# Modulation products from unsplit fp32 weights in column groups, remote tokens in place and in pairs, and a ring of six weight slots

## What was changed

- The mod steps leave the list. The shift and scale columns of `w_ada` come as 16 units of their own, each with 2 of 8 feature tiles for 256 shift and 256 scale columns, so that four units (a "pair") complete the modulation of two feature tiles. They have buffers of their own (`mod_a`, `mod_b`, in the place where remote tokens come later), 16 loads without a wait. They are not split: TensorE multiplies fp32 `csil` (128x32, two columns in use) by the fp32 unit, each feature tile in one of four column groups of 32; `sum_parts` adds the four groups in the product that turns the rows.
- The own tokens (272) are one unit, squared by ScalarE and added up by VectorE; they are modulated, split and used by the first q step two feature tiles at a time, as each pair is done.
- The context chunk is unit 1. The 14 remote chunks go in pairs (units 2 to 8), one pair every 9/4 steps, loaded straight to their place (`hrem_raw`) without `xt`, and modulated in twos and fours (up to 128x512 at once).
- The ring has six slots until the kv stage and five behind it; splits run one unit further ahead.
- All loads of x and all spills are issued by SyncE, in one order with the weights.

The core of the diff:

```diff
+NU = 2 + REM // 2
+PAIRS = KT // 2
+PER_PAIR = 4
+MOD_UNITS = PAIRS * PER_PAIR
...
-RING = 5
+RING = 6
+MOD_LATE = 12
...
-    order = [("mod", j) for j in range(4)] + [("q", j) for j in range(4)]
+    order = [("q", j) for j in range(4)]
...
+KV_UNITS = STEPS[FIRST["kv"]].units[0]
+SLOT = [n % RING for n in range(KV_UNITS)]
+_kept = [s for s in SLOT[-RING:] if s != RING - 1]
+SLOT += [_kept[n % len(_kept)] for n in range(UNITS - KV_UNITS)]
+BEFORE = [max((m for m in range(n) if SLOT[m] == SLOT[n]), default=None) for n in range(UNITS)]
...
         early = ExitStack()
+        with ExitStack() as st:
+            sb(st, "before_mod", [P, 8 * UNIT])
+            rdiag0 = sb(st, "rdiag0", [P, TOK])
+            mod_rows = sb(st, "mod_rows", [P, 2, 512])
+            wif = sb(st, "wif", [P, KT, N_IF])[:, :, :]
+            sb(st, "after_rows", [P, 2 * UNIT - TOK - 2 * 512 - P])
+            mod_b = sb(st, "mod_b", [P, MOD_UNITS - MOD_LATE, UNIT])
+            sb(st, "first_pair", [P, 2 * UNIT])
+            mod_a = sb(st, "mod_a", [P, MOD_LATE, UNIT])
...
+            rdiag = sb(st, "rdiag", [P, 2, 2 * P])
+            csil = sb(st, "csil", [P, KT, 32])
+            whi_end = sb(st, "whi_end", [P, UNIT], F32R)
+            wraw_end, wlo_end = raw_and_part(st, "wlo_end", [P, UNIT])
...
+        SUMS_AT, ROOTS_AT, SCALED_AT, MODULATED_AT, HIGH_AT, LOW_AT, GATES_AT = ({s: [] for s in range(-1, len(STEPS))} for _ in range(7))
+        STEP_OF = [0, 1] + [3 + (u - 2) * 9 // 4 for u in range(2, NU)]
+        for u in range(1, NU):
+            SUMS_AT[STEP_OF[u]].append(u)
+            ROOTS_AT[STEP_OF[u] + 1].append(u)
+            SCALED_AT[STEP_OF[u] + 2].append(u)
...
+        MODULATED = [(1, 1), (2, 3), (4, 5), (6, 7), (8, 8)]
...
+        for n, (first, last) in enumerate(MODULATED):
+            at = STEP_OF[last] + 3
+            for half in range(2):
+                MODULATED_AT[at + half].append((n, half))
+            chunks = [-1] if n == 0 else list(range(2 * (first - 2), 2 * (last - 1)))
+            for k, c in enumerate(chunks):
+                HIGH_AT[at + 2 + k // 2].append((n, c))
+                LOW_AT[at + 3 + k // 2].append(c)
+            GATES_AT[at + 4 + (len(chunks) - 1) // 2].append(n)
+            GATES_END = at + 4 + (len(chunks) - 1) // 2 + 1
+        GROUPED = [(0, 3, 1)] + [(3 + at, min(4, REM - at), 1 + min(at + 4, REM)) for at in range(0, REM, 4)]
...
+        X_AT = {i: [] for i in range(len(STEPS))}
+        for u in range(3, NU):
+            for k in range(2):
+                X_AT[STEP_OF[u] - 4 + k].append((u, k))
+        def ahead(s):
+            if s.i < FIRST["kv"]:
+                return [2 * s.i + 3, 2 * s.i + 4]
+            if s.i == FIRST["kv"]:
+                return [s.units[-1]]
+            return next_units(s)
...
                 sp.dma_start(cT[:, :, :], c_cols).then_inc(c_loaded, 16)
...
+                load_mod(0)
+                sp.dma_start(cst[:, 0:N_FIRST], consts[:, 0:N_FIRST]).then_inc(const_loaded, 16)
+                sp.dma_start(h_raw(1, 0), x_own).then_inc(x_loaded[0], 16)
+                load_mod(1)
+                sp.dma_start(wif, w_if).then_inc(wif_loaded, 16)
+                load_mod(2)
+                load(0)
+                load_mod(3)
+                load(1)
+                load(2)
+                sp.dma_start(h_raw(1, 1), x_ctx).then_inc(x_loaded[1], 16)
+                load(3)
+                sp.dma_start(cst[:, N_FIRST:], consts[:, N_FIRST:]).then_inc(more_const_loaded, 16)
+                load_x(2, 0)
+                load_x(2, 1)
+                load(4)
+                load(5)
+                sp.wait_ge(m_used, MOD_UNITS)
+                for i in range(FIRST["kv"]):
+                    load(RING + 2 * i)
+                    if i:
+                        spill(STEPS[i - 1])
+                    if RING + 2 * i + 1 < KV_UNITS + RING - 1:
+                        load(RING + 2 * i + 1)
+                    for u, k in X_AT[i]:
+                        load_x(u, k)
+                spill(STEPS[FIRST["kv"] - 1])
+                for n in range(KV_UNITS + RING - 1, UNITS):
+                    load(n)
...
+                    if u == 1:
+                        pool.wait_ge(x_loaded[1], 16)
+                        x, sq = h_raw(1, 1), h_raw(0, 1)
+                        part = [sq[:, 0:n, :] for n in (4, 2, 1)], [sq[:, n:2 * n, :] for n in (4, 2, 1)]
+                    else:
+                        pool.wait_ge(x_loaded[u], 32)
+                        x, sq = (h_raw(r, u).rearrange("p c k t -> p c (k t)") for r in (1, 0))
+                        part = [sq[:, :, 0:n * P] for n in (4, 2, 1)], [sq[:, :, n * P:2 * n * P] for n in (4, 2, 1)]
...
+                power(0)
+                for u in range(1, NU):
+                    tree(u)
                     power(u)
...
+                def mod_products(m):
+                    j, uu = m // PER_PAIR, m % PER_PAIR
+                    pe.wait_ge(m_loaded[m], 16)
+                    if uu == 0 and j >= 2:
+                        pe.wait_ge(rows_taken, j - 1)
+                    for k in range(2):
+                        K = 2 * uu + k
+                        q = 32 * (K % 4)
+                        last = nc.tensor.matmul(blk[1][q:q + 32, j % 2, :], csil[:, K, :], w_mod_at(m)[:, k * 512:(k + 1) * 512],
+                                                start=(K < 4), stop=(K >= 4), tile_position=(0, q))
+                    last.then_inc(m_used, 1)
+                def first_products(s, K):
+                    uu, k = K // 4, K % 4
+                    n = s.units[uu]
+                    for f in range(2):
+                        for q, (l, r) in enumerate(PASSES):
+                            last = nc.tensor.matmul(blk[s.p][:, f, 0:TOK], w_part(l, n)[:, k * DH + f * P:k * DH + (f + 1) * P],
+                                                    hown[r][:, K, 0:TOK], start=(K == 0 and q == 0), stop=(K == KT - 1 and q == 2))
+                    return last
...
                     for n in range(4):
-                        last = nc.tensor.transpose(side[1][:, (4 * j + n) * 4:(4 * j + n + 1) * 4],
-                                                   mod_rows[:, (j % 2) * 512 + n * P:(j % 2) * 512 + (n + 1) * P], ident[0:4, 0:4])
+                        last = nc.tensor.matmul(side[1][:, (4 * j + n) * 2:(4 * j + n + 1) * 2], mod_rows[:, j % 2, n * P:(n + 1) * P],
+                                                sum_parts, start=True, stop=True)
                     last.then_inc(mod_turned, 1)
...
+                pe.wait_ge(c_silu, 1)
+                for m in range(5):
+                    mod_products(m)
+                pe.wait_ge(const_loaded, 16)
+                turn_rows(0)
+                mod_products(5)
+                sum_squares(0)
+                mod_products(6)
+                spread(0)
+                mod_products(7)
+                mod_products(8)
+                turn_rows(1)
+                for m in range(9, 13):
+                    mod_products(m)
+                turn_rows(2)
+                mod_products(13)
+                q0 = STEPS[0]
+                pe.wait_ge(w_split, 1)
+                for K in range(4):
+                    if K % 2 == 0:
+                        pe.wait_ge(pair_ready, K // 2 + 1)
+                    last = first_products(q0, K)
+                last.then_inc(w_used, 1)
+                mod_products(14)
+                mod_products(15)
+                turn_rows(3)
+                pe.wait_ge(w_split, 2)
+                for K in range(4, KT):
+                    if K % 2 == 0:
+                        pe.wait_ge(pair_ready, K // 2 + 1)
+                    last = first_products(q0, K)
+                last.then_inc(w_used, 1)
...
+                take_rows(0)
+                dve.wait_ge(const_loaded, 16)
+                make_mod(0)
+                first_squares()
+                mean_square(0)
+                diagonal(0)
                 dve.wait_ge(wif_hi, 1)
                 nc.vector.tensor_tensor(few_if[1], wif, few_if[0].bitcast(F32), ALU.subtract).then_inc(wif_split, 1)
-                dve.wait_ge(const_loaded, 16)
+                scale(0)
+                modulate_pair(0)
+                take_rows(1)
+                low_pair(0)
+                make_mod(1)
+                modulate_pair(1)
+                low_pair(1)
+                take_rows(2)
+                make_mod(2)
+                modulate_pair(2)
+                split(0)
+                low_pair(2)
+                take_rows(3)
+                make_mod(3)
+                modulate_pair(3)
+                split(1)
+                low_pair(3)
+                split(2)
...
```

More of the change, by code:

```diff
@@ L303, in build @@
         w_loaded = [sem(f"w_loaded{s}") for s in range(RING)]
+        m_loaded = [sem(f"m_loaded{n}") for n in range(MOD_UNITS)]
+        m_used = sem("m_used")
         w_hi, w_split, w_used = sem("w_hi"), sem("w_split"), sem("w_used")
```

(96 more changed lines are left out.)

297 lines of the change are left out of this document (111 added, 186 removed).

## The computation

```python
mod_ctx = silu(c_ctx)[None] @ w_ada + b_ada        # (1, 3*1024)
mod_lat = silu(c) @ w_ada + b_ada
shift, scale, gate = split(mod, 3)
h = rmsnorm(x, norm_g) * (1 + scale[:, None]) + shift[:, None]
p = h @ w_in                                       # q k v o z_a g_if u v_b z_b g_a g_b, 1024 wide each (g_if: 16)
h_a = mlstm_bidir(heads(q), heads(k), heads(v), if_pre, C0, n0, m0, n_chunks)   # 4 heads of 256, chunks of 128
y_a = sigmoid(o) * h_a * silu(z_a)
y_b = u * spatial_gate(v_b, g_sgu, w_s, b_s) * silu(z_b)
merged = sigmoid(g_a) * (y_a @ w_proj_a) + sigmoid(g_b) * (y_b @ w_proj_b)
out = rmsnorm(x + gate[:, None] * (merged @ w_out), norm_f)
```

## Baseline

| | us |
|---|---|
| median of 3 runs | 880.58 |
| lowest, highest run | 877.91, 947.44 |
| span of the profiled execution, slowest core (7) | 877.8 |
| spans of the 8 cores | 869.3 to 877.8 |

### Its profile

One profiled execution on the slowest core, in us unless ns is written; L12 is line 12 of the kernel. 1 busy time (PEld: TensorE's weight loads), 2 busy tenths in 40 slices (PEclk: granted clock), 3 DMA queues, 4 the chain that ended last, 5 costly groups with the idle time before them and its releaser, 6 DMA issues.

```text
span 877.8 us, 13492 instructions; the slowest of 8 cores (869.3 to 877.8 us)
## 1 busy us (share of the span) xinstructions
PE 825.3 (94%) x5018; PEld 748.7 (85%) x5018; DVE 456.9 (52%) x721; ACT 304.0 (35%) x492; POOL 152.4 (17%) x132
## 2 busy tenths in 40 slices
PE   4729999999999999999999999999999999999995
PEld 2529998899999888888888888888999999988995
DVE  3795888888554222322332234223434557668773
ACT  4445676658544111211120112111325332334330
POOL 0665865673000000000000000000010000000011
PEclk8658999999999999999999999999999999999997
DMA  8856775656666000310031002000486532446841
GB/s 235 249 165 166 221 233 171 196 176 204 162 196 214 0 1 1 96 49 1 1 96 48 1 13 84 25 1 24 145 253 202 191 122 90 124 163 204 218 145 75
DMA packets 32815, 108.91 MB, mean 124 GB/s; under 512 B 3676, under 2 KB 5980, under 8 KB 32112
## 3 DMA queue, kind: packets, MB, share of 16 engines
q1 hardware_dynamic: 21888, 77.15, 29.6%
q0 software_dynamic: 3744, 16.36, 5.3%
q10 hardware_dynamic: 7120, 14.55, 5.3%
HBM read 97.15 MB, written 10.90 MB: 123 GB/s over the span
## 4 chain that ended last, share of the span: by engine, by line
PE 77%; DVE 9%; issue 5%; DMA 4%; ACT 3%; POOL 1%; ACTq 0%; DVEq 0%; SPq 0%; POOLq 0%
PE blk L788 35%; PE blk L828 21%; PE blk L804 8%; PE side L899 5%; DMA wlo_raw<-w_units 3%; DVE wlo L1101 3%; ACT whi L580 1%; ACT hrem_raw L597 1%; PE side L872 1%; PE side L939 1%; PE blk L775 1%; DVE hrem_raw L1125 1%; DMA xt<-x_own 1%; PE side L937 1%; PE side L997 1%
## 5 line engine op out<-in xcount | busy, mean ns | idle before, releaser
L788 PE MATMUL blk<-whi,hrem 128*128 128x512 f32 x896 | 280.6, 389 | 0.0
L1101 DVE TENSOR_TENSOR wlo<-wlo_raw,whi 128x1024 fp32r<-128x1024 f32 x142 | 184.7, 1323 | 92.7 <-ACT whi L580 90.2
L828 PE MATMUL blk<-hown,whi 128*128 128x272 f32 (+1 forms) x1024 | 206.6, 298 | 0.0
L788 PEld LDWEIGHTS blk<-whi,hrem 128*128 128x128 f32 x896 | 168.3, 188 | 34.3
L580 ACT ACTIVATE whi<-wlo_raw 128x1024 fp32r<-128x1024 f32 x144 | 147.4, 1052 | 116.6 <-DMA wlo_raw<-w_units 115.5
L788 PE MATMUL blk<-wlo,hrem 128*128 128x512 f32 x448 | 174.5, 389 | 0.0
L828 PEld LDWEIGHTS blk<-hown,whi 128*128 128x128 f32 x1024 | 167.4, 192 | 0.1
L828 PE MATMUL blk<-hown,wlo 128*128 128x272 f32 (+1 forms) x512 | 155.1, 303 | 10.5 <-DVE hown L1145 10.0
L1186 DVE SCALAR_TENSOR_TENSOR kslot<-blk,ew,kslot 128x256 fp32r<-128x256 f32 x56 | 27.1, 483 | 210.4 <-ACT vslot L623 210.4
L621 ACT ACTIVATE kslot<-blk,ew 128x256 fp32r<-128x256 f32 x56 | 26.5, 473 | 252.1 <-PE blk L788 236.8
L828 PEld LDWEIGHTS blk<-hown,wlo 128*128 128x128 f32 x512 | 98.3, 192 | 10.9 <-issue 10.6
(11 more groups left out here) (254 smaller groups left out, 979.9 us busy)
## 6 DMA issues: line engine op xcount, KB each, us to landing
wlo_raw<-w_units SPq DMA_DIRECT2D x144, 512.0 KB, 4.4
xt<-x_rem ACTq DMA_DIRECT2D x14, 512.0 KB, 5.0
own_d<-stage ACTq DMA_DIRECT2D x20, 272.0 KB, 3.9
run_state<-state POOLq DMA_DIRECT2D x4, 514.0 KB, 5.8
state_d<-run_state POOLq DMA_DIRECT2D x4, 514.0 KB, 4.1
Sh<-state_d POOLq DMA_DIRECT2D x4, 514.0 KB, 4.9
state_out<-Sh POOLq DMA_DIRECT2D x4, 514.0 KB, 5.8
uz<-own_d POOLq DMA_DIRECT2D x1, 1088.0 KB, 15.3
```

Source lines behind the costliest of these rows:

```text
L788: last = nc.tensor.matmul(b[:, c, :], hrem[l][:, 2 * s.g + c, K, :], wring[r][:, slot_of(n), k * 512:(k + 1) * 512], start=(K == 0 and q = ...
L828: last = nc.tensor.matmul(b[:, f, 0:hi - lo], wring[l][:, slot_of(n), k * DH + f * P:k * DH + (f + 1) * P], src[r][:, K, lo:hi], start=(K ...
L1101: nc.vector.tensor_tensor(wring[1][:, slot_of(n), :], wraw[:, slot_of(n), :], wring[0][:, slot_of(n), :].bitcast(F32), ALU.subtract).then_ ...
```

## Forecast, written ahead of the run

The prediction took the start as bound by modulation DMA, then a serial tail, with TensorE nearly always busy afterwards. Gaining 20 to 23 us there, less 2 to 4, gave 19 us gain: 861.5 us, range 852 to 874.

## Timing with the edit

New time over old: 1.0138, so slower.

| | before | after |
|---|---|---|
| median us | 880.66 (4 runs, 877.91 to 947.44) | 890.16 (4 runs, 888.84 to 891.57) |
| ratio of the times, 95% interval | | 1.0138 (1.012 to 1.0156) |
| span of the profiled execution, slowest core | 877.8 (core 7) | 889.8 (core 2) |

A forecast was written before the change was run, and what follows sets the result against it.

The forecast's parts named there:

- The start: Ahead of q 0's end: q 0 ends at 50 to 53 us against 73.4, so 20 to 23 us gained.
- TensorE busy nearly all the time behind the start: From the first projection block to the end: whatever the start loses or saves moves the end almost one to one.
- The 28 steps keep their work: Before the key-value stage: work unchanged, 2 to 4 us taken back for q 1 to q 3 weights and GpSimd's paired trees.
- The last modulation unit lands at 40 to 43 us: Start, DMA: some 10.4 MB at 260 to 280 GB/s from 3 us on land by then.
- TensorE can keep up with unsplit fp32 products: Modulation at the start: 32 products of 512 columns need some 33 us at full clock, less if column groups overlap.
- The serial tail: Between last modulation landing and q 0: 17.8 us shrinks to one pair's tail, about a third, 6 to 7 us.
- The way to the other side: In most of the 28 steps: in-order DMA and full VectorE stall TensorE over 1.4 us each, about 900 us; slower, chance 0.05.

## Looking back

### Why the prediction was wrong

**Forecast and outcome.** The prediction said 861.5 us (852 to 874), 19 us less than before. Measured were 890.16 us against 880.66, 1.4% slower. Two terms failed. The start was to save 20 to 23 us and saved 3.8; the steps between the first projection step (q 0) and the key-value stage were to cost 2 to 4 us and cost 12.9. The first is the larger miss, the second makes the kernel slower than before.

**The main cause** of the slower time is the order of GpSimd's work for the remote tokens, now in pairs. For each pair GpSimd makes a tree (squares 3.6 us, three sums 6.3) and, from its total, the inverse root; VectorE puts the roots on two diagonals, which TensorE needs to spread them. The next tree starts straight behind a root. Its first instruction, 3.59 us long, holds up VectorE's two diagonals: 3.67 us for both where they take 0.48 when GpSimd waits for them, and TensorE stands still behind them, four times, 14.1 us in all. Behind this lies a second limit: root, diagonals and next tree must fit into hardly more than two steps of 6.4 us (13.2 us from a root's start to the tree's end where the tree waits for the diagonals). In the change TensorE waited only 0.8 us for a tree, but with the tree held back until the diagonals were made it waited 4.4 us, and 3.4 once for the scaling, and with shorter instructions 10.9.

With the remote trees left out the kernel took 867.4 us, ratio 0.9871, and the stretch from the end of q 0 to the key-value stage 192.6 us instead of 216.1 (203.2 before the change): the trees cost 23.5 us of it. With all work kept, but each tree made ahead of the root before it and loads earlier to match, the kernel took 874.6 us, ratio 0.9951 (0.9933 to 0.9969) against 1.0138 for the change: 1.8% less by the two ratios, and faster than before. Holding the tree back behind the diagonals alone gave ratio 1.010, shorter instructions alone 1.0107. How much of the last kernel's gain is the order and how much the earlier loads was not taken apart; in the change GpSimd's squares waited only 2.1 us in all for tokens.

The Trainium skill, page "SBUF — State Buffer", section "Who interferes with whom", states that VectorE and GpSimd share one pair of ports as an exclusive lock: a VectorE operation in a two-port mode, which `tensor_scalar` can enter, contends with GpSimd, and the one that issued first keeps the pair for its whole instruction. By the same section a VectorE operation with two inputs in SBUF contends with a GpSimd instruction that reads SBUF, and one with at most one input there, outside those modes, does not contend. This case agrees: the diagonals (`tensor_scalar`) ended with GpSimd's instruction (3.67 us against 0.48), the splits, which make the low part of a weight unit from two inputs in SBUF, took 1620 ns on the mean with the trees and 1217 without, and the scaling, which reads one of its two inputs from PSUM, took 1206 ns beside the trees and 1210 without. The other way round, squares that GpSimd began behind a split took 4.39 us instead of 3.59. Which mode the diagonals ran in, no trace shows.

**TensorE busy nearly all the time behind the start, so that a saving there moves the end one to one.** The passing on held: with q 0 ending 6.2 us earlier the stretch behind it took 216.8 us instead of 216.1. "Busy nearly all the time" hid the limit: before the change, too, TensorE waited 6.5 us there for the same diagonals, with single chunks whose squares took GpSimd 2.0 us, so the path through GpSimd was already close behind TensorE's own.

**The 28 steps keep their work, less 2 to 4 us for first weights and paired trees.** This term gave the change its sign: it measured 12.9 us of loss. The work was the same, but its pieces on GpSimd were twice as long. The prediction asked whether the trees fit into two steps, that is for GpSimd's throughput; what counted was a chain with a root and VectorE's products in it, and what a long instruction holds up. TensorE's waits in the stretch rose from 7.4 to 16.4 us. The rest of the loss was not taken apart; the granted clock fell to 0.84 of full speed, a mix of 2.4 and 1.2 GHz, in two of the stretches of 22 us with such waits or right behind one, with 1.00 between them.

**The last modulation unit lands at 40 to 43 us.** A little cautious: it landed at 38.0. DMA ran at a share of 0.99 and 318 GB/s from 22 to 44 us.

**TensorE can keep up with unsplit fp32 products.** Held: the four instructions of a unit took 1.92 us at half clock, though each shows 1.06, as two column groups ran at a time; TensorE waited 12.8 us for these weights.

**The serial tail behind that landing shrinks to that of one pair, 6 to 7 us, and q 0 ends at 50 to 53 us.** This is the step that missed by most: q 0 ended at 67.3 us on the profiled core, 29 us behind the last landing. The chains of the pairs (rows, turning, modulation, split) went one behind the other through TensorE and VectorE. Turning the rows of a pair took 1.8 us at half clock. The third pair was modulated beside GpSimd's first tree, in 3.6 us instead of 1.1, and as the split of the first q weights stood behind it on VectorE, q 0 started 4.4 us late. The last two units stood behind 5.7 us of q products. With these two units put first, q 0 ended at 60.1 instead of 66.3 (medians of the cores) and the ratio fell from 1.0138 to 1.0097. The rest was read from the timeline only.

**The way to the other side** that the prediction gave, 900 us by one in-order DMA queue and a full VectorE in most of the 28 steps, came near the result by its size and not by its mechanism: with spills and token loads back on ScalarE the kernel was no faster (ratio 1.0177), and VectorE looked full (20.4 of 22 us) as held-up instructions count as busy; without the trees it was busy 16.4 us in that stretch.

**What stays open:** the key-value stage, whose code is as it was, takes 345.2 us instead of 342.5 in the changed kernel and in all variants of it; two thirds of its products take 393 ns on the mean instead of 389, the others 391 instead of 389. No run was made for it.

### What to carry to other kernels

- Pairing or batching work on a side engine makes its instructions longer. Before doing it, look for what the neighbours start while one runs: here 0.5 us of VectorE products behind a root took as long as what was left of GpSimd's instruction, and TensorE waited with them.
- For a recurring chain (tree, sum, root, diagonal, spread) add up one round against the interval between rounds, and not the engine's load alone. If it is tight, put the next round's long part ahead of this round's short one; with the same work this gave more than either local remedy alone.
- "Busy" on VectorE beside a working GpSimd does not measure its load: compare the mean of one instruction (1620 against 1217 ns) before calling the engine full.
- Sum the start's chain engine by engine, in the order in which each engine takes it up: a tail of "one pair" holds only if nothing else stands in front of that pair.

### What the runs showed of the hardware

- VectorE `tensor_scalar` products of 128x128 in SBUF that met a GpSimd instruction ended with it: 3.67 us for two beside one of 3.59 us, 0.48 without; with GpSimd's instructions cut in half a diagonal took 884 ns on the mean, 1567 before the cut.
- Sixteen unsplit fp32 units with weights landing at 318 GB/s left TensorE busy 15.7 of 22 us, at a granted clock of 0.50 (1.2 GHz) throughout, where before the change it was 0.66 in the same stretch. The earlier q 0 met half clock again: its first 24 products took 5.7 us, where 24 take 3.0 us at full clock.
- In two executions two of the eight cores (6 and 7 in one, 4 and 5 in the other) were granted 0.79 to 0.80 of full speed from 60 to 220 us, while the other two of their die had 0.94 to 0.96. It cost the two 4 to 5 us in that stretch; one kind of 128x272 product (`whi_end`) took 310 ns on core 6 where it took 289 on core 5.
